# A two-layer hybrid decoder on eight cores: other slots and engines for the weight conversion, and mixer and FFN steps interleaved 86 to 38

## The chip, the cores and the metric

The program runs on all 8 cores of one Trainium2 chip. Each core computes one of the 8 sequences of the batch (2048 tokens of width 1024) with the same weights, and no core talks to another. The metric is device time in microseconds of the slowest core.

## The reference

Two layers, each a token mixer, a gated MLP and a per-layer embedding, with residual additions, and a last RMSNorm:

```python
for i in range(DEPTH):                                   # DEPTH = 2
    z = rmsnorm(x, norm_mix_gain[i]) @ w_in[i]           # 1024 -> 3072
    a_u, a_gate, b_q, b_f, b_v, b_g, c_b, c_c, c_v = split(z)
    y_a = rglru_group(...)       # width-4 causal conv, two gates, linear recurrence, head norm (384 wide)
    y_b = hgrn2_group(...)       # gated recurrence with an outer-product state, chunks of 64 (384 wide)
    y_c = shortconv_group(...)   # b * conv3(c * v), head norm (256 wide)
    x = x + concat(y_a, y_b, y_c) @ w_out[i]
    # conv_ffn: up-projection 1024 -> 2*2816, causal width-3 conv, silu(g) * u, down-projection
    x = x + conv_ffn(rmsnorm(x, norm_ffn_gain[i]), ffn_w_up[i], ffn_conv_w[i], ffn_w_down[i])
    x = x + sigmoid(x @ ple_w_gate[i]) * (p[i] @ ple_w_proj[i])
return rmsnorm(x, final_norm_gain)
```

## The kernel before

**Tiles and stages.** The residual lies in SBUF, features on partitions (`x_res`, 8 chunks of 128 x 2048). Tokens go in 4 tiles of 512 per layer. `stage_M(l, i)` (L463) is the mixer of a tile, `stage_F(l, i)` (L720) its MLP and embedding; both are Python generators that yield after a step of work. The main loop (L827) takes the 8 (layer, tile) pairs in order and in stage k lets `interleave` (L817) emit mixer tile k and FFN tile k-1 by turns: one step of the mixer, one of the FFN, until one is used up, then the rest of the other alone. Stage 0 has only a mixer, stage 8 only an FFN, and the last norm and the output follow. Every engine runs its instructions strictly in the order in which they were emitted.

**Mixer steps** (69 yields): the norm; ten steps of the input projection with two output chunks of 128 each (L480 to L531), the last four chunks together with the first short conv; 4 for the two short conv chunks (L533 to L548); 5 for each of three RG-LRU chunks (L550 to L601: conv on DVE, two gate matmuls with two sigmoids and two exponentials on ACT, logarithm and exponential on ACT, scan on DVE, head norm); 7 for each of three HGRN2 chunks (L604 to L665: logarithm, scan, exponentials, products on DVE, then matmuls `kdT` and scores, mask product `Pm` on DVE at L655, matmul into `po` at L662); 8 state chunks (L666); 6 for three norms (L689); 4 for the output projection (L705).

**FFN steps** (37 yields): the norm; 22 up-steps (L727 to L759); 8 steps of the down-projection (L760 to L771), which only add into `x_res` on DVE; the load of `p` with its transposes; 4 steps for the gate and one for the embedding product (L772 to L815). An up-step has two halves, gate and up: 8 matmuls into one of the two banks `accF`; on ACT the copy of the two tokens carried over (L737), the eviction to `pre` (L739) and the carry for the next tile (L741); on DVE the conv (L744, twice L748). Then ACT's Silu of the gate half (L754) and DVE's product (L756).

**Weights.** They come as f32 and are used as bf16. `conv_emit(l)` (L340) converts the next weight group of a layer (60 per layer, mostly of two units of 128 x 1024): SP loads a unit into one of two staging buffers `wst`, an engine casts it into one of two buffers `cvt` (layer 0: POOL, ACT and DVE by turns; layer 1: POOL), and POOL's queue stores it to the DRAM scratch `wscr`. Every use of a group, in each of the four tiles, loads it from `wscr` on SP into one of four slots `wbf`; `w_next` (L390) keeps these loads up to three groups ahead, in the recorded order of use, and `issue` (L378) emits, ahead of such a load, the conversions up to that group, in layer 0 up to three groups further. One group of layer 1 is converted with every third weight load from the 60th on (L402); what is left is converted at once when layer 1's first weights are asked for (L382, L408). Casts stand in their engine's program order, ahead of the matmuls for whose weights `w_next` is called.

The lines that the prediction's steps touch:

```python
ce = ("pool", "act", "dve")[t % 3] if l == 0 else "pool"                  # L358
conv_upto(0, min(g + 3, 58))                                              # L381
if l2 == 0 and n_layers > 1 and q2 >= 59 and q2 % 3 == 0: conv_emit(1)    # L402
```

## Time and profile before

| | |
|---|---|
| median of two runs | 3143.5 us (3126.24 and 3160.77) |
| profiled execution | 3126.24 us, span of its slowest core 3125.2 us |
| spans of the 8 cores | 3102.4 to 3125.2 us |
| busy, of the span | PE 64%, PE weight load 29%, DVE 49%, ACT 42%, POOL 9% |
| moved by DMA | 421.80 MB, mean 135 GB/s |

No engine is busy for two thirds of the span. The page's shares are averages over stages that differ: the first four stages convert weights beside the computation, the others do not. So the stages are looked at one at a time, cut where PE begins the first input-projection matmul of a mixer tile. A row of a window gives the stretch (from the span's start), its length, the busy time of each engine in it with the number of instructions, the TensorE clock granted as a share of full speed, the busy share of the DMA engines (1.03 is all of them) and what they moved; the windows of stages below are k = 1, 2, 3, 4 and 7.

### The profile page before, as it was taken

How to read it: one execution, taken by the hardware profiler on the slowest of the kernel's cores; microseconds unless marked ns; L12 is line 12 of the kernel's file. 1: busy time of each engine (PE TensorE's matmuls, PEld its weight loads, DVE VectorE, ACT ScalarE, POOL GpSimd, SP SyncE). 2: the span in 40 equal slices, each digit the busy share in tenths (PEclk: the TensorE clock that was granted, in tenths of full speed). 3: DMA queues.
4: the chain of work that ended last, by engine and by line, in shares of the span. 5: the costliest groups of instructions: out<-in, count | busy, mean ns of one | idle time of the engine just before them, and what ended most of it. 6: DMA issues, size and time to landing. Idle time of an engine off the chain costs nothing.

```text
span 3125.2 us, 33683 instructions; the slowest of 8 cores (3102.4 to 3125.2 us)
## 1 busy us (share of the span) xinstructions
PE 2011.4 (64%) x9174; PEld 891.6 (29%) x9328; DVE 1542.0 (49%) x2722; ACT 1324.7 (42%) x2576; POOL 291.5 (9%) x401
## 2 busy tenths in 40 slices
PE   3151684444785759675396759675976678576785
PEld 3020231111342324222142324232432234232333
DVE  1114555513566357644356455654565456635824
ACT  1134355412456326542255426543555245633423
POOL 0210022121121202112400000000000000000000
PEclk6575797866798869786698869886997779886996
DMA  6760387575383738555642314221331223131332
GB/s 190 212 209 0 111 277 231 178 220 168 121 264 113 217 93 246 161 170 167 197 164 67 102 43 132 89 82 60 109 108 60 95 75 122 62 114 48 111 105 108
DMA packets 276392, 421.80 MB, mean 135 GB/s; under 512 B 15888, under 2 KB 197136, under 8 KB 276208
## 3 DMA queue, kind: packets, MB, share of 16 engines
q1 hardware_dynamic: 258224, 362.60, 37.7%
q0 software_dynamic: 17984, 57.03, 4.6%
q8 instruction: 80, 1.31, 0.2%
q14 instruction: 104, 0.85, 0.1%
HBM read 354.16 MB, written 65.40 MB: 134 GB/s over the span
## 4 chain that ended last, share of the span: by engine, by line
PE 36%; DVE 19%; DMA 16%; ACT 15%; issue 11%; POOL 1%; DVEq 1%; SPq 0%; ACTq 0%; another core or an unknown queue 0%; POOLq 0%
PE ps_accF L276 20%; PE ps_accM L276 14%; DMA wscr<-sb_cvt 9%; DVE sb_t16F L748 5%; DMA sb_wst<-w_up 2%; ACT L754 1%; DMA sb_io<-p 1%; ACT sb_t16F L754 1%; POOL sb_cvt L363 1%; DVE sb_t32F L810 1%; DVE sb_t32M L557 1%; PE ps_po L276 1%; DVE sb_t16F L744 1%; DMA sb_wbf<-wscr 1%; ACT sb_t16F L739 1%
## 5 line engine op out<-in xcount | busy, mean ns | idle before, releaser
L276 PE MATMUL ps_accF<-sb_hyF,sb_wbf 128*128 128x512 bf16 x3264 | 864.8, 420 | 183.1 <-ACT sb_t16F L737 94.8
L748 DVE SCALAR_TENSOR_TENSOR sb_t16F<-sb_t16F,sb_par 128x512 bf16<-128x512 bf16 x704 | 550.4, 782 | 74.8 <-DVE sb_t16F L748 0.9
L276 PEld LDWEIGHTS ps_accF<-sb_hyF,sb_wbf 128*128 128x128 bf16 x3328 | 344.0, 105 | 629.7 <-issue 333.4
L276 PE MATMUL ps_accM<-sb_hyM,sb_wbf 128*128 128x512 bf16 x1816 | 455.0, 406 | 92.1 <-DMA sb_wbf<-wscr 47.8
L276 PE MATMUL ps_accF<-sb_a_buf,sb_wbf 128*128 128x512 bf16 x1383 | 337.1, 402 | 57.4 <-DMA sb_wbf<-wscr 31.2
L744 DVE TENSOR_SCALAR sb_t16F<-sb_t16F,sb_par 128x512 bf16<-128x512 bf16 x352 | 128.0, 364 | 327.6 <-ACT sb_fcar L741 324.1
L276 PEld LDWEIGHTS ps_accM<-sb_hyM,sb_wbf 128*128 128x128 bf16 x1856 | 189.5, 103 | 341.2 <-issue 151.0
L739 ACT ACTIVATE sb_t16F<-ps_accF 128x512 bf16<-128x512 f32 x352 | 210.3, 597 | 153.0 <-PE ps_accF L276 124.5
L363 POOL CAST sb_cvt<-sb_wst 128x1024 bf16<-128x1024 f32 (+1 forms) x159 | 162.3, 1021 | 743.2 <-DMA sb_wst<-w_up 325.7
L276 PEld LDWEIGHTS ps_accF<-sb_a_buf,sb_wbf 128*128 128x128 bf16 x1408 | 143.0, 102 | 247.0 <-issue 104.6
L276 PE MATMUL ps_accM<-sb_t16M,sb_cbf 128*128 128x512 bf16 x49 | 26.3, 538 | 252.7 <-ACT sb_t16M L436 197.6
L365 POOL DMA_DIRECT2D wscr<-sb_cvt x238 | 129.2, 543 | 530.4 <-ACT sb_cvt L360 162.6
L754 ACT ACTIVATE sb_t16F<-sb_t16F 128x512 bf16<-128x512 bf16 x176 | 110.8, 630 | 150.4 <-DVE sb_t16F L748 149.4
L363 DVE CAST sb_cvt<-sb_wst 128x1024 bf16<-128x1024 f32 (+1 forms) x39 | 25.0, 641 | 255.7 <-DMA wscr<-sb_cvt 183.3
L754 ACT ACT_TABLE_LOAD x85 | 109.1, 1283 | 89.1 <-DVE sb_t16F L748 87.8
L360 ACT ACTIVATE sb_cvt<-sb_wst 128x1024 bf16<-128x1024 f32 (+1 forms) x40 | 40.0, 1000 | 242.4 <-DMA wscr<-sb_cvt 195.8
L769 DVE TENSOR_TENSOR sb_x_res<-sb_x_res,ps_accF 128x512 f32<-128x512 f32 x64 | 43.8, 685 | 154.3 <-PE ps_accF L276 154.3
L276 PEld LDWEIGHTS ps_accM<-sb_t16M,sb_cbf 128*128 128x128 bf16 x64 | 6.6, 103 | 327.1 <-issue 327.1
L276 PE MATMUL ps_accM<-sb_t16M,sb_onesD 128*128 128x512 bf16 x93 | 35.8, 458 | 91.9 <-ACT sb_t16M L424 80.6
L756 DVE TENSOR_TENSOR sb_a_buf<-sb_t16F 128x512 bf16<-128x512 bf16 x176 | 77.0, 437 | 26.9 <-ACT sb_t16F L754 13.4
L655 DVE TENSOR_TENSOR sb_Pm<-ps_accM,sb_cbf 128x512 bf16<-128x512 f32 x48 | 33.2, 691 | 105.8 <-PE ps_accM L276 105.8
L715 DVE TENSOR_TENSOR sb_x_res<-sb_x_res,ps_accM 128x512 f32<-128x512 f32 x64 | 44.0, 687 | 83.3 <-PE ps_accM L276 75.0
(127 smaller groups left out, 2214.8 us busy)
## 6 DMA issues: line engine op xcount, KB each, us to landing
sb_wbf<-wscr SPq DMA_DIRECT2D x344, 512.0 KB, 3.6
wscr<-sb_cvt POOLq DMA_DIRECT2D x204, 256.0 KB, 5.4
sb_wst<-w_up SPq DMA_DIRECT2D x88, 512.0 KB, 6.8
sb_wbf<-wscr SPq DMA_DIRECT2D x128, 352.0 KB, 3.6
sb_wst<-w_in SPq DMA_DIRECT2D x48, 512.0 KB, 5.9
sb_wst<-w_down SPq DMA_DIRECT2D x32, 512.0 KB, 4.7
sb_io<-x SPq DMA_DIRECT2D x16, 512.0 KB, 3.6
sb_wst<-w_out SPq DMA_DIRECT2D x16, 512.0 KB, 6.2
```

The source lines that it names most:

```text
L276: S.op("pe", lambda e: e.matmul(out, lhsT, rhs, start=start, stop=stop, skip_group_check=skip), r=r, w=w, signal=signal)
L360: S.op("act", lambda e, s_=s_, c_=c_, n=n: e.activation(out=cvt[c_][:, 0:n], in_=wst[s_][:, 0:n], func=AF.Copy), r=[wst_b[s_]], w=[cvt_b[c_]])
L363: S.op(ce, lambda e, s_=s_, c_=c_, n=n: e.tensor_copy(out=cvt[c_][:, 0:n], in_=wst[s_][:, 0:n]), r=[wst_b[s_]], w=[cvt_b[c_]])
L365: S.dma(("cvo", c_), lambda e, c_=c_, off=off, n=n, g=g: e.dma_start(out=wscr[l, g, :, off:off + n], in_=cvt[c_][:, 0:n]), r=[cvt_b[c_]], ...
L655: S.op("dve", lambda e, h=h, psc=psc: e.tensor_tensor(out=Pm[:, h, :, :], in0=psc[:].rearrange("p (j t) -> p j t", j=4), in1=mask_b.unsque ...
L715: S.op("dve", lambda e, xs=xs, pst=pst: e.tensor_tensor(out=xs, in0=xs, in1=pst[:], op=ALU.add), r=[pst_b, xb_[n][i]], w=[xb_[n][i]])
L739: S.op("act", lambda e, pre=pre, pst=pst: e.activation(out=pre[:, 2:TT + 2], in_=pst[:], func=AF.Copy), r=[pst_b], w=[preb])
L744: S.op("dve", lambda e, pre=pre, cv=cv, ci=ci: e.tensor_scalar(out=cv[:, 0:TT], in0=pre[:, 2:TT + 2], scalar1=pc(l, "ffn_cw", 44 * 2 + ci) ...
L748: S.op("dve", lambda e, pre=pre, cv=cv, ci=ci, tap=tap: e.scalar_tensor_tensor(out=cv[:, 0:TT], in0=pre[:, tap:tap + TT], scalar=pc(l, "ff ...
L754: S.op("act", lambda e, gc=gc, sgt=sgt: e.activation(out=sgt[:, 0:TT], in_=gc[:, 0:TT], func=AF.Silu), r=[gcb], w=[sgtb])
L756: S.op("dve", lambda e, sgt=sgt, uc=uc, j=j: e.tensor_tensor(out=a_buf[:, j, :], in0=sgt[:, 0:TT], in1=uc[:, 0:TT], op=ALU.mult), r=[sgtb, ...
L769: S.op("dve", lambda e, xs=xs, pst=pst: e.tensor_tensor(out=xs, in0=xs, in1=pst[:], op=ALU.add), r=[pst_b, xb_[n][i]], w=[xb_[n][i]])
```

## The change

It has four parts. The conversion of layer 0 may use the two `io` buffers as two more staging buffers, runs up to five groups ahead instead of three, and its casts go to ACT, DVE, POOL, ACT, DVE by turns. The conversion of layer 1 begins when layer 0's is complete, goes on with every second weight load instead of every third, and a third of its casts goes to ACT. The carry of the FFN conv (L741) is copied from `pre` in SBUF instead of from the PSUM bank. And `interleave` no longer takes turns one to one: it takes a mixer step as long as mixer steps times 38 are not more than FFN steps times 86, else an FFN step.

```diff
--- before.py
+++ after.py
@@ -336,6 +336,12 @@
     scr_b = [[[Buf(f"scr{l}_{g}_{u}") for u in range(2)] for g in range(NGRP)] for l in range(n_layers)]
     conv_order = list(range(12)) + [G_GATES] + list(range(12, 59))
     cvs = {"n": [0] * n_layers, "tot": 0}
+    S.newsem(("cvj", 0))
+    S.newsem(("cvj", 1))
+    stg_slots = [(wst[0], wst_b[0], ("cvi", 0)), (wst[1], wst_b[1], ("cvi", 1))]
+    stg_slots0 = [(wst[0], wst_b[0], ("cvi", 0)), (wst[1], wst_b[1], ("cvi", 1)),
+                  (io[0], io_b[0], "io0"), (io[1], io_b[1], "io1")]
+    cvt_slots = [(cvt[0], cvt_b[0], ("cvo", 0)), (cvt[1], cvt_b[1], ("cvo", 1))]
 
     def conv_emit(l):
         idx = cvs["n"][l]
@@ -347,24 +353,27 @@
         for ui, (src, k, off, n) in enumerate(units):
             t = cvs["tot"]
             cvs["tot"] += 1
-            s_, c_ = t % NSTG, t % NCVT
+            sl_ = stg_slots0 if l == 0 else stg_slots
+            st_t, st_b, st_sem = sl_[t % len(sl_)]
+            cv_t, cv_b, cv_sem = cvt_slots[t % len(cvt_slots)]
+            inq = "sp"
             if k is None:
-                S.dma(("cvi", s_), lambda e, s_=s_, src=src, n=n: e.dma_start(out=wst[s_][:, 0:n], in_=src),
-                      w=[wst_b[s_]])
+                S.dma(st_sem, lambda e, st_t=st_t, src=src, n=n: e.dma_start(out=st_t[:, 0:n], in_=src),
+                      w=[st_b], q=inq)
             else:
-                S.dma(("cvi", s_), lambda e, s_=s_, src=src, n=n, k=k: e.dma_start(
-                    out=wst[s_][:, 0:n].rearrange("p (k n) -> p k n", k=k),
-                    in_=src.rearrange("(k p) n -> p k n", p=128)), w=[wst_b[s_]])
-            ce = ("pool", "act", "dve")[t % 3] if l == 0 else "pool"
+                S.dma(st_sem, lambda e, st_t=st_t, src=src, n=n, k=k: e.dma_start(
+                    out=st_t[:, 0:n].rearrange("p (k n) -> p k n", k=k),
+                    in_=src.rearrange("(k p) n -> p k n", p=128)), w=[st_b], q=inq)
+            ce = ("act", "dve", "pool", "act", "dve")[t % 5] if l == 0 else ("pool", "pool", "act")[t % 3]
             if ce == "act":
-                S.op("act", lambda e, s_=s_, c_=c_, n=n: e.activation(out=cvt[c_][:, 0:n], in_=wst[s_][:, 0:n], func=AF.Copy),
-                     r=[wst_b[s_]], w=[cvt_b[c_]])
+                S.op("act", lambda e, st_t=st_t, cv_t=cv_t, n=n: e.activation(out=cv_t[:, 0:n], in_=st_t[:, 0:n], func=AF.Copy),
+                     r=[st_b], w=[cv_b])
             else:
-                S.op(ce, lambda e, s_=s_, c_=c_, n=n: e.tensor_copy(out=cvt[c_][:, 0:n], in_=wst[s_][:, 0:n]),
-                     r=[wst_b[s_]], w=[cvt_b[c_]])
-            S.dma(("cvo", c_), lambda e, c_=c_, off=off, n=n, g=g: e.dma_start(out=wscr[l, g, :, off:off + n],
-                                                                             in_=cvt[c_][:, 0:n]),
-                  r=[cvt_b[c_]], w=[scr_b[l][g][ui]], q="pool")
+                S.op(ce, lambda e, st_t=st_t, cv_t=cv_t, n=n: e.tensor_copy(out=cv_t[:, 0:n], in_=st_t[:, 0:n]),
+                     r=[st_b], w=[cv_b])
+            S.dma(cv_sem, lambda e, cv_t=cv_t, off=off, n=n, g=g: e.dma_start(out=wscr[l, g, :, off:off + n],
+                                                                            in_=cv_t[:, 0:n]),
+                  r=[cv_b], w=[scr_b[l][g][ui]], q="pool")
         return True
 
     def conv_upto(l, g):
@@ -378,7 +387,7 @@
     def issue(l, g, qi):
         conv_upto(l, min(g, 58) if l > 0 else g)
         if l == 0 and g < 58:
-            conv_upto(0, min(g + 3, 58))
+            conv_upto(0, min(g + 5, 58))
         if l > 0:
             while conv_emit(l):
                 pass
@@ -399,7 +408,7 @@
                 q2 = ws["issued"]
                 l2, g2 = stream[q2]
                 issue(l2, g2, q2)
-                if l2 == 0 and n_layers > 1 and q2 >= 59 and q2 % 3 == 0:
+                if l2 == 0 and n_layers > 1 and cvs["n"][0] >= NGRP and q2 >= 59 and q2 % 2 == 0:
                     conv_emit(1)
                 ws["issued"] += 1
         sl = qi % NW
@@ -738,8 +747,8 @@
                      r=[fcar_b[ci]], w=[preb])
                 S.op("act", lambda e, pre=pre, pst=pst: e.activation(out=pre[:, 2:TT + 2], in_=pst[:], func=AF.Copy),
                      r=[pst_b], w=[preb])
-                S.op("act", lambda e, pst=pst, ci=ci: e.activation(out=fcar[:, ci, :], in_=pst[:, TT - 2:TT], func=AF.Copy),
-                     r=[pst_b], w=[fcar_b[ci]])
+                S.op("act", lambda e, pre=pre, ci=ci: e.activation(out=fcar[:, ci, :], in_=pre[:, TT:TT + 2], func=AF.Copy),
+                     r=[preb], w=[fcar_b[ci]])
                 cv, cvb = t16F.get()
                 S.op("dve", lambda e, pre=pre, cv=cv, ci=ci: e.tensor_scalar(
                     out=cv[:, 0:TT], in0=pre[:, 2:TT + 2], scalar1=pc(l, "ffn_cw", 44 * 2 + ci), scalar2=None,
@@ -814,14 +823,23 @@
                  r=[tmb, xb_[n][i]], w=[xb_[n][i]])
         yield
 
+    MY, FY = 86, 38
+
     def interleave(ga, gb):
-        gens = [g for g in (ga, gb) if g is not None]
-        while gens:
-            for g in list(gens):
+        pa = pb = 0
+        while ga is not None or gb is not None:
+            if gb is None or (ga is not None and pa * FY <= pb * MY):
                 try:
-                    next(g)
+                    next(ga)
+                    pa += 1
                 except StopIteration:
-                    gens.remove(g)
+                    ga = None
+            else:
+                try:
+                    next(gb)
+                    pb += 1
+                except StopIteration:
+                    gb = None
 
     tiles = [(l, i) for l in range(n_layers) for i in range(NT)]
     for k in range(len(tiles) + 1):
```

## Rows read from the trace of the kernel before

**Rows 1.** Windows by stage: us, busy PE PEld DVE ACT POOL, clock, DMA, GB/s.

```profile
370.00:830.00 460.00, 256.27 (x1110) 108.14 (x1127) 200.70 (x349) 180.90 (x335) 86.91 (x129) 0.77 0.65 200
830.00:1177.00 347.00, 244.69 (x1116) 106.04 (x1135) 195.87 (x325) 157.71 (x311) 65.51 (x78) 0.82 0.54 169
1177.00:1562.00 385.00, 241.16 (x1109) 104.67 (x1126) 203.60 (x344) 158.41 (x311) 100.07 (x134) 0.78 0.63 190
1562.00:1889.00 327.00, 237.83 (x1111) 104.77 (x1130) 172.26 (x313) 156.22 (x307) 1.58 (x2) 0.84 0.29 95
...
2546.00:2876.00 330.00, 238.02 (x1113) 104.52 (x1131) 180.80 (x326) 155.07 (x304) 0.00 (x0) 0.84 0.27 88
```

**Rows 2.** Windows by part of stage 5, the same columns.

```profile
1889.00:1966.00 77.00, 75.40 (x409) 36.84 (x417) 46.98 (x81) 46.26 (x103) 0.00 (x0) 0.99 0.43 138
1966.00:2067.00 101.00, 59.26 (x205) 22.99 (x208) 62.45 (x104) 58.99 (x124) 0.00 (x0) 0.83 0.20 66
2067.00:2112.00 45.00, 40.85 (x177) 17.74 (x178) 20.44 (x32) 15.68 (x22) 0.00 (x0) 0.96 0.37 120
2112.00:2151.00 39.00, 25.72 (x106) 10.05 (x108) 15.06 (x24) 15.14 (x24) 0.00 (x0) 0.80 0.32 103
2151.00:2217.00 66.00, 36.32 (x218) 17.01 (x221) 34.10 (x86) 21.55 (x37) 0.00 (x0) 0.63 0.11 36
```

**Rows 3.** Windows inside the last of these parts, the mixer alone.

```profile
2170.00:2194.00 24.00, 10.16 (x93) 5.31 (x89) 13.62 (x54) 9.60 (x17) 0.00 (x0) 0.50 0.01 1
2194.00:2209.00 15.00, 14.95 (x63) 6.41 (x62) 5.45 (x8) 0.83 (x2) 0.00 (x0) 0.89 0.33 106
```

**Rows 4.** Timeline of stage 8, the FFN alone: start, duration, instruction.

```profile
2892.36 0.43 DVE L756 TENSOR_TENSOR sb_a_buf<-sb_t16F 128x512 bf16<-128x512 bf16 x1
...
2896.84 0.42 DVE L756 TENSOR_TENSOR sb_a_buf<-sb_t16F 128x512 bf16<-128x512 bf16 x1
```

**Rows 5.** Windows of stage 0, the mixer alone: short convs, RG-LRU, HGRN2.

```profile
216.00:231.00 15.00, 1.17 (x2) 0.21 (x2) 6.98 (x11) 5.58 (x9) 1.84 (x2) 0.50 0.58 197
231.00:290.00 59.00, 4.79 (x9) 0.72 (x9) 20.94 (x31) 27.60 (x39) 0.00 (x0) 0.50 0.00 0
290.00:318.00 28.00, 8.21 (x59) 5.29 (x60) 15.82 (x25) 7.78 (x12) 0.00 (x0) 0.50 0.00 1
```

**Rows 6.** Timeline of stage 5, RG-LRU with up-steps; in brackets idle before, releaser.

```profile
2001.24 0.54 DVE L552 TENSOR_SCALAR sb_t32M<-sb_au,sb_par 128x512 f32<-128x512 bf16 x1
...
2015.16 0.35 DVE L744 TENSOR_SCALAR sb_t16F<-sb_t16F,sb_par 128x512 bf16<-128x512 bf16 x1 [4.53 <-ACT sb_fcar L741]
...
2017.30 1.28 ACT L754 ACT_TABLE_LOAD   x1 [1.34 <-DVE sb_t16F L748]
...
2018.59 0.63 ACT L754 ACTIVATE sb_t16F<-sb_t16F 128x512 bf16<-128x512 bf16 x1
...
2044.91 0.54 DVE L552 TENSOR_SCALAR sb_t32M<-sb_au,sb_par 128x512 f32<-128x512 bf16 x1
```

**Rows 7.** Line group of ACT in stage 5: count, busy, mean ns, idle before.

```profile
L754 ACT ACT_TABLE_LOAD x12 | 15.4, 1283 | 10.8 <-DVE sb_t16F L748 10.8
```

**Rows 8.** Line group of ACT's casts in the whole span, with releasers.

```profile
L360 ACT ACTIVATE sb_cvt<-sb_wst 128x1024 bf16<-128x1024 f32 (+1 forms) x40 | 40.0, 1000 | 242.4 <-DMA wscr<-sb_cvt 195.8 <-DMA sb_wst<-w_up 33.1 <-DMA sb_wst<-w_in 10.4
```

**Rows 9.** Windows by part of stage 1.

```profile
370.00:500.00 130.00, 98.28 (x464) 44.76 (x471) 67.23 (x106) 61.92 (x130) 24.59 (x36) 0.89 0.85 257
500.00:600.00 100.00, 49.27 (x169) 18.87 (x172) 66.14 (x107) 60.13 (x116) 17.64 (x28) 0.81 0.59 185
600.00:720.00 120.00, 47.18 (x155) 17.73 (x158) 19.39 (x31) 21.24 (x27) 31.96 (x49) 0.70 0.71 219
```

**Rows 10.** Timeline ahead of stage 4: its first input-projection matmuls.

```profile
1562.76 3.56 PE L276 MATMUL ps_accM<-sb_hyM,sb_wbf 128*128 128x512 bf16 x9 [39.59 <-DMA sb_wbf<-wscr]
```

**Rows 11.** Window with the highest DMA rate, in stage 2.

```profile
880.00:900.00 20.00, 19.84 (x119) 10.14 (x119) 14.35 (x23) 11.32 (x30) 6.96 (x8) 1.00 1.03 320
```

**Rows 12.** Line group of the carry copy in the whole span.

```profile
L741 ACT ACTIVATE sb_fcar<-ps_accF 128x2 bf16<-128x2 f32 x352 | 58.8, 167 | 0.0
```

## Prediction

> **What bounds the kernel now.** I read the stage windows first, then one stage cut into parts, then the order of time inside a part, then the line groups and waits of the conversion. "Stage k" is mixer tile k beside FFN tile k-1; I cut at the first input-projection matmul.
>
> The stages differ [rows 1]: 460, 347 and 385 us for k = 1, 2, 3, which also convert weights, and 327 to 330 us for each of the four clean ones, k = 4 to 7. A clean stage has five parts [rows 2]: 77 us, input projection beside ten FFN up-steps, PE busy 75 of 77; 101 us, twelve up-steps beside short conv and RG-LRU, no engine over 62%; 45 us, down-projection; 39 us, the per-layer embedding; 66 us, the mixer's rest alone. That rest is what another order could cover: the rest of HGRN2, 24 us of state chunks and norms with PE busy 10, 15 of output projection [rows 3], and 8 to the next matmul.
>
> The 101 us part decides. There neither DVE nor ACT is full, yet adding work beside work saves nothing:
> - The FFN alone repeats an up-step every 4.48 us (same DVE instruction, one step on) [rows 4]; 22 steps, one pattern.
> - The mixer alone in stage 0: 15 us for the short convs, 59 for three RG-LRU chunks (19.7 each), 28 for three HGRN2 chunks [rows 5].
> - Five up-steps interleaved with the five mixer steps of one RG-LRU chunk take 2044.91 - 2001.24 = 43.7 us [rows 6]. The sum of both alone is 5 x 4.48 + 19.7 = 42.1. Overlap: none.
>
> The reason is in the same rows. DVE stands 4.53 us before an L744 until ACT has evicted, because ACT, in program order, first ran a mixer step's table loads, sigmoids and exponentials; ACT then stands 1.34 us at L754 for DVE. The two hand a chain to and fro, so the sum, not the larger, is the time. Real overlap exists only where one partner is pure PE work: input and down-projection.
>
> **Part 1, the interleave.** A mixer stage has 69 yields, not the 86 of MY; an FFN stage 37. With 86:38 about 2.26 mixer steps go per FFN step, so the mixer ends with the last down-projection step and the embedding part has no partner. Counting out the order of one stage:
> - Input projection meets only four up-steps: 12 + 4 weight groups of 16 matmuls. The old part ran 12 + 10 groups in 77 us [rows 2], 3.5 each, so 16 x 3.5 = 56.
> - The other 18 up-steps meet all short conv, RG-LRU and HGRN2. By the no-overlap reading: 18 x 4.48 + 15 + 59 + 28 = 183 us. One thing is new: in two of three HGRN2 chunks the up-step's matmuls stand in PE's order behind the third step, whose matmuls (L662) wait for a DVE multiply (L655), which itself queues behind the previous up-step's conv. FFN matmul, eviction and conv then start late: followed, about 27 us per chunk with three up-steps, where the sum is 9.3 + 13.4 = 22.7. I add 12 for the three chunks: 195. Bounds: 183, and 207 if it is twice that. Below 183 lies the first rival.
> - Down-projection: 176 matmuls, 11 times 16, at the same 3.5 us 38; output projection 15 [rows 3]; of the 24 us of chunks and norms about 12 stay exposed (every second chunk waits for the state of the one before; one norm stalls PE about 4 us), with 3 more for two chunks ahead of it. Sum 68, bounds 60 and 77.
> - Embedding alone: 39 [rows 2], less 2 because its input load now runs beside the last output-projection group: 37.
> - Start of the next stage: 8, less about 3, since its first squares can run while PE waits for DVE in the embedding: 5.
>
> Clean stage: 56 + 195 + 68 + 37 + 5 = 361 against 328, so +33; from the bounds +10 to +55. What was covered before (seven mixer steps under the down-projection, one HGRN2 chunk under the embedding, six more up-steps under the input projection) is worth more than the tail that gets covered.
>
> More switches between FFN and mixer functions also mean more table loads: L754's Silu alone loads 12 times in this stage [rows 7], all lines 30; the new order gives about 41 by my count. A load to its ACTIVATE takes 2018.59 - 2017.30 = 1.29 us [rows 6], and those loads are inside the hand-followed 195. The Trainium skill, "ScalarE: Activation LUTs", section "What ACT_TABLE_LOAD costs", adds a drain of about 1.38 us to each switch, 2.66 in all. By that an estimate of 11 x 1.38 = 15 us more per stage would come on top; these rows show no such gap.
>
> **Part 2, layer-0 conversion.** Staging slots go from two to four (the io buffers), lookahead from 3 to 5 groups, casts from thirds to ACT 2/5, DVE 2/5, POOL 1/5. The two bf16 output slots stay. ACT stood 195.8 us ahead of its casts for the store that frees such a slot and 43.5 for a load [rows 8]: the added slots loosen the smaller wait. Stage 1 lost 460 - 328 = 132 us: 130 - 77 = 53 in the input projection, 120 - 45 = 75 in the down-projection [rows 9], the rest after. In the new order the input projection meets half as many converted groups (+15 to +27), the long middle part takes most of the stream and hid it before (100 us [rows 9] against 101); its 29 ACT and DVE casts add up to 25, I take 10. The down-projection has about 26 units left, against 37 in 120 us: 26 x 3.2 = 84 against 68, +16. With 5 after, +52 (30 to 80). Stage 1: 361 + 52 = 413 against 460, -47. Stage 0: two more groups to convert against faster loads, 0 (-10 to +15).
>
> **Part 3, layer-1 conversion.** Every second weight group instead of every third, not before layer 0 is done, a third of the casts on ACT. By my count all is done within stages 2 and 3, about 29 groups each, so the flush that lets PE stand 39.6 us before stage 4 [rows 10] is gone. Price: 20 groups, POOL only, cost 347 - 328 = 19 us in stage 2. Now 29, denser where they hurt: in the 56 us of input projection 16 weight groups (8.4 MB) and 8 converted ones (1.6 MB each with the store) are 21 MB, at the 320 GB/s of the fullest slice [rows 11] 66 us, +10; the down-projection about the same; 19 ACT casts of 1.0 us each, some waiting for their load in ACT's order, ahead of evictions for which PE waits. I take +40 per stage (26, as before per group, to 60). Stage 2: 401 against 347, +54. Stage 3: 401 against 385, +16.
>
> The Trainium skill, "DMA: Bandwidth & Descriptors", section "Specifications", gives about 358 GB/s of HBM per core; by that the same 21 MB would take an estimated 59 us, +3 instead of +10. No slice here reaches it.
>
> **Part 4, fcar.** L741 reads the SBUF copy, not PSUM: the bank comes free one copy (0.167 us [rows 12]) sooner, and L741 now waits for the end of L739. Both lie in the 1.34 us in which ACT waits for DVE [rows 6]; if that cover were gone and the wait as long as the copy, it would be 352 x 0.167 = 59 us. I take 0.
>
> **Sum.** Stages 4 to 7: 4 x 33 = 132, less 3 for those of 329 and 330. 129 - 47 + 54 + 16 + 0 = +152. On the profiled execution (3126.2 us; span 3125.2; the faster of the two runs, whose median is 3143.5): 3278, say 3280.
>
> **Rivals.**
> - A, faster: the middle part overlaps after all. Mixer steps in a row let ACT run ahead of DVE, and DVE's own work bounds. DVE busy there: less than 4.48 an up-step, 80, and 44 for the mixer [rows 5]: 124 us. Halfway between 124 and 195 is 160: stage 326, total 3280 - 7 x 35 = 3035. It decides from 173 us down (total even); below 167 it is 2% faster. For it: idle on both engines. Against: the 43.7 us.
> - B, no change: no PE-order penalty (-12 x 7 = -84), layer-1 conversion at its old price per group (-28), stage 1 hidden to +20 (-32): 3136.
> - C, much slower: ACT casts wait as they did, 242 us idle for 40 casts, 6 us each [rows 8]. Forty of layer 1 at 6 us, 240 instead of the 80 taken: 3440.
> - D, a drain behind every table load: 15 x 7 = 105 us: 3385. That gap is absent in [rows 6]; it is the skill page's rule above.
>
> **Chances.** Forecast (3200 to 3380) 0.50, A 0.22, B 0.17, C 0.08, D 0.03. A measurement of this kernel tells about 2% from no change: under 3081 is faster, over 3206 slower. Faster 0.22, same 0.18, slower 0.60. The forecast's own range is 3200 to 3380; for 8 in 10 I reach into A and C: 3040 to 3400.
>
> **What would show it.** Clean stages of 350 to 375 us with no mixer tail; a middle part near 195 with DVE idle before L744 for ACT as often as now; PE before the first matmul of stage 4 without the 39.6 us; stage 1 near 413; stages 2 and 3 near 400 with DMA at its ceiling in the first 60 us. I am wrong if the middle part is under 170, or if stages 4 to 7 are not longer than 330.

## The result and the profile after

The changed kernel takes 1.114 times as long as the kernel before on the same chips, 95% interval 1.109 to 1.119; the medians are 3483.8 us and 3132.8. In some executions, half of the changed kernel's among them, the cores of one die have a lower granted clock and take longer, so ratios and medians here leave those out, and stages are read on cores while their die kept its clock. Forecast was slower, at 3280. The direction was right; but the difference is 351 us, the forecast had 152, and its range ended at 3400.

The stages of the changed kernel are read on core 2, which lasts 3476.8 us: 352 more than core 6 of before (3125.2). The parts of stage 5 are read on core 6.

**By stage.** Windows of the changed kernel on core 2, k = 1 to 5, cut as in [rows 1] at the first input-projection matmul; the same columns (us, busy PE PEld DVE ACT POOL, clock, DMA, GB/s):

```profile
379.05:848.72 469.67, 263.65 (x1131) 108.41 (x1130) 195.93 (x352) 207.03 (x353) 68.95 (x109) 0.76 0.61 189
848.72:1285.45 436.73, 257.56 (x1132) 107.52 (x1131) 195.15 (x324) 195.22 (x338) 71.84 (x95) 0.79 0.54 169
1285.45:1723.54 438.09, 260.18 (x1131) 107.61 (x1130) 186.09 (x337) 190.32 (x336) 58.94 (x83) 0.78 0.43 139
1723.54:2098.85 375.31, 245.06 (x1132) 104.67 (x1131) 178.17 (x323) 177.05 (x319) 0.00 (x0) 0.80 0.24 78
2098.85:2474.96 376.11, 243.59 (x1132) 104.73 (x1130) 178.28 (x324) 177.00 (x319) 0.00 (x0) 0.81 0.24 77
```

| stage | before | forecast | after |
|---|---|---|---|
| 1 | 461 | 413 | 470 |
| 2 | 346 | 401 | 437 |
| 3 | 387 | 401 | 438 |
| clean (4 to 6) | 326 to 330 | 361 | 375 to 376 |

A clean stage, which converts nothing, lost 48 us instead of 33. Stage 1, which should have gained 47, lost 9. Stage 0 lost 9 as well (379 against 370), where 0 was taken.

**By part of stage 5.** On core 6, the same columns; the parts are input projection, short convs, RG-LRU, HGRN2, down-projection with chunks, norms and output projection, embedding, start of the next stage:

```profile
2097.40:2154.60 57.20, 56.59 (x325) 28.38 (x329) 23.19 (x40) 31.21 (x58) 0.00 (x0) 0.98 0.41 138
2154.60:2179.00 24.40, 14.04 (x45) 5.31 (x44) 15.39 (x26) 12.77 (x25) 0.00 (x0) 0.72 0.19 65
2179.00:2275.40 96.40, 38.75 (x125) 14.32 (x125) 49.27 (x81) 57.80 (x99) 0.00 (x0) 0.68 0.12 39
2275.40:2355.00 79.60, 40.43 (x203) 18.73 (x206) 50.68 (x88) 44.27 (x87) 0.00 (x0) 0.76 0.16 52
2355.00:2430.00 75.00, 61.80 (x314) 27.33 (x321) 24.05 (x70) 8.69 (x13) 0.00 (x0) 0.91 0.31 99
2430.00:2467.00 37.00, 26.59 (x93) 10.22 (x95) 10.79 (x17) 15.59 (x27) 0.00 (x0) 0.79 0.32 110
2467.00:2475.70 8.70, 5.13 (x13) 1.01 (x10) 4.82 (x8) 6.82 (x12) 0.00 (x0) 0.73 0.07 29
```

Input projection 57 (forecast 56), middle 24 + 96 + 80 = 200 (195), tail 75 (68), embedding 37 (37), start 9 (5). Every part is at or over its term, and the misses add to 17 (15 on core 2). In the middle no engine is busy for two thirds of a part: 200 us against 183 for the same work done alone [rows 4, 5].

**Inside RG-LRU.** Timeline of the same stage and core, DVE first, then ACT (start, duration, instruction, idle before and releaser in brackets). L561 begins a chunk:

```profile
2178.99 0.54 DVE L561 TENSOR_SCALAR sb_t32M<-sb_au,sb_par 128x512 f32<-128x512 bf16 x1
...
2207.75 0.55 DVE L561 TENSOR_SCALAR sb_t32M<-sb_au,sb_par 128x512 f32<-128x512 bf16 x1
...
2224.39 0.35 DVE L753 TENSOR_SCALAR sb_t16F<-sb_t16F,sb_par 128x512 bf16<-128x512 bf16 x1 [7.16 <-ACT sb_t16F L748]
...
2243.98 0.54 DVE L561 TENSOR_SCALAR sb_t32M<-sb_au,sb_par 128x512 f32<-128x512 bf16 x1
...
2189.18 1.27 ACT L581 ACTIVATE sb_t32M<-ps_accM,sb_par 128x512 f32<-128x512 f32 x2
2190.47 1.28 ACT L587 ACT_TABLE_LOAD   x1
2191.76 0.72 ACT L587 ACTIVATE sb_t32M<-sb_t32M,sb_der 128x512 f32<-128x512 f32 x1
```

A chunk with two up-steps takes 2207.75 - 2178.99 = 28.8 us; alone they are 19.7 + 2 x 4.48 = 28.7. The next, with three, takes 36.2 against 33.1, and in it DVE stands 7.16 us for an eviction that ACT runs after a mixer step. Over the whole middle DVE stands 12 times, 35.6 us, ahead of that line (L753) for ACT; in the 101 us part of before it was 12 times and 21.2 us ahead of the same operation (L744). So the no-overlap reading of [rows 6] holds in the new order too.

### The profile page after: what moved, and what is told of

Read it like the earlier page. It is cut to its first block, busy times and chain, and to the rows that moved or that the text cites. A ratio compares the mean times of both kernels' runs of the same rounds, so it can differ in the third digit from the quotient of the medians.

```text
span 3532.3 us, 33988 instructions; the slowest of 8 cores (3469.8 to 3532.3 us)
## 1 busy us (share of the span) xinstructions
PE 2176.3 (62%) x9328; PEld 922.7 (26%) x9328; DVE 1521.9 (43%) x2730; ACT 1509.5 (43%) x2694; POOL 235.0 (7%) x345
## 4 chain that ended last, share of the span: by engine, by line
PE 37%; ACT 19%; DVE 18%; DMA 13%; issue 10%; POOL 1%; DVEq 1%; SPq 1%; ACTq 0%; POOLq 0%
PE ps_accF L276 23%; PE ps_accM L276 12%; DMA wscr<-sb_cvt 6%; DVE sb_t16F L757 5%; ACT L763 2%; ACT sb_t16F L763 2%; ACT L423 2%; DVE sb_t32M L566 2%; DMA sb_io<-p 1%; ACT sb_t16F L748 1%; DVE sb_t16F L753 1%; DMA sb_wst<-w_up 1%; ACT sb_t32M L423 1%; PE ps_po L276 1%; DVE sb_t32F L819 1%
## 5 line engine op out<-in xcount | busy, mean ns | idle before, releaser
L276 PE MATMUL ps_accF<-sb_hyF,sb_wbf 128*128 128x512 bf16 x3328 | 954.6, 451 | 77.3 <-ACT sb_t16F L748 47.6
L757 DVE SCALAR_TENSOR_TENSOR sb_t16F<-sb_t16F,sb_par 128x512 bf16<-128x512 bf16 x704 | 537.8, 764 | 75.4 <-DVE sb_t16F L757 1.8
L276 PE MATMUL ps_accM<-sb_hyM,sb_wbf 128*128 128x512 bf16 x1856 | 467.1, 413 | 113.8 <-DVE sb_hyM L710 32.5
L276 PEld LDWEIGHTS ps_accF<-sb_hyF,sb_wbf 128*128 128x128 bf16 x3328 | 366.3, 112 | 647.6 <-issue 467.7
L276 PE MATMUL ps_accF<-sb_a_buf,sb_wbf 128*128 128x512 bf16 x1408 | 387.7, 442 | 1.7 <-DMA sb_wbf<-wscr 1.6
L753 DVE TENSOR_SCALAR sb_t16F<-sb_t16F,sb_par 128x512 bf16<-128x512 bf16 x352 | 126.8, 360 | 478.1 <-ACT sb_t16F L748 477.6
L369 ACT ACTIVATE sb_cvt<-sb_wst 128x1024 bf16<-128x1024 f32 (+2 forms) x64 | 61.8, 966 | 350.0 <-DMA wscr<-sb_cvt 157.7
L276 PEld LDWEIGHTS ps_accF<-sb_a_buf,sb_wbf 128*128 128x128 bf16 x1408 | 153.6, 111 | 218.8 <-issue 140.7
L778 DVE TENSOR_TENSOR sb_x_res<-sb_x_res,ps_accF 128x512 f32<-128x512 f32 x64 | 44.0, 687 | 298.8 <-PE ps_accF L276 298.8
L819 DVE TENSOR_TENSOR sb_t32F<-sb_a_buf,ps_accF 128x512 f32<-128x512 bf16 x64 | 43.6, 681 | 238.6 <-PE ps_accF L276 238.6
L372 POOL CAST sb_cvt<-sb_wst 128x1024 bf16<-128x1024 f32 (+1 forms) x91 | 94.1, 1034 | 399.8 <-DMA sb_wst<-w_down 134.6
L276 PE MATMUL ps_po<-sb_Pm,sb_vtok 128*64 128x128 bf16 x192 | 27.8, 295 | 109.2 <-DVE sb_Pm L664 109.2
```

Source lines behind the costliest of these rows:

```text
L276: S.op("pe", lambda e: e.matmul(out, lhsT, rhs, start=start, stop=stop, skip_group_check=skip), r=r, w=w, signal=signal)
L369: S.op("act", lambda e, st_t=st_t, cv_t=cv_t, n=n: e.activation(out=cv_t[:, 0:n], in_=st_t[:, 0:n], func=AF.Copy), r=[st_b], w=[cv_b])
L372: S.op(ce, lambda e, st_t=st_t, cv_t=cv_t, n=n: e.tensor_copy(out=cv_t[:, 0:n], in_=st_t[:, 0:n]), r=[st_b], w=[cv_b])
L753: S.op("dve", lambda e, pre=pre, cv=cv, ci=ci: e.tensor_scalar(out=cv[:, 0:TT], in0=pre[:, 2:TT + 2], scalar1=pc(l, "ffn_cw", 44 * 2 + ci) ...
L757: S.op("dve", lambda e, pre=pre, cv=cv, ci=ci, tap=tap: e.scalar_tensor_tensor(out=cv[:, 0:TT], in0=pre[:, tap:tap + TT], scalar=pc(l, "ff ...
L778: S.op("dve", lambda e, xs=xs, pst=pst: e.tensor_tensor(out=xs, in0=xs, in1=pst[:], op=ALU.add), r=[pst_b, xb_[n][i]], w=[xb_[n][i]])
```

## The experiments

Two things were to be separated first: the order of the steps and the conversion. All times are of kernels beside the kernel before on the same chip; stage lengths are read on core 6, as those of before, unless it is said otherwise.

**Only the interleave.** The new `interleave` in the kernel before:

```diff
+    MY, FY = 86, 38
-            for g in list(gens):
+            if gb is None or (ga is not None and pa * FY <= pb * MY):
```

> The kernel before with the 86:38 order and nothing else of the change. Theory 1 (the order makes the loss: mixer steps and up-steps that both use ACT and DVE add up instead of overlapping): a clean stage takes 378 us as in the changed kernel, 48 more than before, over seven stages about +336, so 3440 to 3480. Theory 2 (the conversion makes most of the loss: casts in ACT's order, denser layer-1 groups): clean stages still 330, total under 3200.

Measured: 1.112 times before (1.102 to 1.121), median 3474.1. Windows of stages 1, 2, 3 and 5:

```profile
361.01:841.35 480.34, 258.02 (x1111) 108.36 (x1132) 200.76 (x349) 192.26 (x343) 92.44 (x133) 0.76 0.61 194
841.35:1235.20 393.85, 245.43 (x1110) 105.34 (x1130) 191.63 (x325) 170.72 (x319) 59.64 (x74) 0.81 0.46 148
1235.20:1698.54 463.34, 244.85 (x1110) 105.69 (x1131) 201.40 (x346) 172.22 (x321) 100.49 (x134) 0.75 0.51 158
2076.18:2451.55 375.37, 242.94 (x1110) 104.92 (x1130) 178.14 (x324) 170.74 (x319) 0.00 (x0) 0.82 0.23 77
```

The clean stage is 375, as in the changed kernel, and the span grew by 338 us (3463.3 against 3125.2). The order makes the loss. PE is busy for 243 us there against 238, so by that estimate longer matmuls, at a lower granted clock, are some 5 of the 47.

**Everything but the interleave.**

```diff
-            if gb is None or (ga is not None and pa * FY <= pb * MY):
+            for g in list(gens):     # one mixer step, one FFN step
```

> The changed kernel with the old order, one mixer step and one FFN step by turns; what is left of the change is the conversion and the carry. Theory 1: clean stages 328, total within 3100 to 3180; stages 2 and 3 are 20 to 70 longer than before without the standstill ahead of stage 4, stage 1 shorter. Theory 2: 3350 or more.

Measured: 1.011 (1.005 to 1.016), median 3157.2. Windows of stages 1 to 4:

```profile
378.31:806.69 428.38, 248.97 (x1112) 106.51 (x1131) 202.48 (x353) 193.47 (x343) 70.10 (x109) 0.78 0.68 208
806.69:1210.16 403.47, 256.51 (x1112) 107.81 (x1130) 190.20 (x323) 183.01 (x329) 74.29 (x98) 0.79 0.59 184
1210.16:1585.38 375.22, 244.63 (x1113) 105.10 (x1130) 189.80 (x337) 176.14 (x325) 57.23 (x80) 0.82 0.51 158
1585.38:1915.86 330.48, 239.52 (x1113) 105.30 (x1131) 178.77 (x323) 163.86 (x309) 0.00 (x0) 0.84 0.25 88
```

The line group of ACT's casts in its stage 2 (count, busy, mean ns, idle before and releasers):

```profile
L369 ACT ACTIVATE sb_cvt<-sb_wst 128x1024 bf16<-128x1024 f32 (+1 forms) x20 | 20.8, 1042 | 97.9 <-DMA sb_wst<-w_up 52.7 <-DMA wscr<-sb_cvt 30.3 <-DMA sb_wst<-w_in 9.4
```

Against before: stage 0 +9, stage 1 -33, stage 2 +58, stage 3 -12, clean stages 0 (so the carry copy costs nothing, as taken). The span grew by 27 us, that of the order alone by 338: together 365, close to the 352 of the whole change. Over a clean stage the three stages carry 100, 75 and 47; the forecast had 52, 40 and 40. And 20 casts on ACT stand 98 us, 4.9 each, mostly for their loads.

**No interleave at all.** Kernel before, mixer tile and then FFN tile:

```diff
-        while gens:
-            for g in list(gens):
+        for g in (ga, gb):
+            if g is not None:
+                for _ in g:
+                    pass
```

> The kernel before with the mixer tile and the FFN tile of a stage emitted one after the other, no interleave at all. By the parts that the trace shows alone, a clean stage is 42 (input projection) + 15 + 59 + 28 (short conv, RG-LRU, HGRN2) + 24 + 15 (chunks and norms, output projection) + 99 + 38 + 37 (22 up-steps, down-projection, embedding) + 8 = 365 us. Theory 1 (up-steps beside RG-LRU and HGRN2 gain nothing): about 365, and so shorter than the 378 of the 86:38 order; total 3350 to 3420. Rival (any interleave gains something, 86:38 only less than one to one): a clean stage over 378, total over 3460.

Measured: 1.138 (1.132 to 1.144). Window from one embedding product to the next, a clean stage:

```profile
2161.30:2536.90 375.60, 235.18 (x1112) 101.77 (x1130) 177.88 (x323) 138.40 (x294) 0.00 (x0) 0.79 0.23 77
```

376 us, where the parts alone summed to 365, and the 86:38 order takes 375 to 378: it gains nothing over no interleave. One to one is 48 us shorter; by the sums of the parts alone an estimated 10 of that come from the input projection with ten up-steps, 20 from the mixer steps under the down-projection and 6 from those under the embedding. The expectation that no interleave would be shorter than 86:38 was wrong, by about the 10 us by which the sum was short; the total was over the 3420 expected, and the surplus over 86:38 arises by the end of stage 1, where the first embedding product (L810) starts at 902.0 us against 822.3.

**Where the conversion costs.** First, layer 1's casts on POOL alone, at the new rate:

```diff
-            ce = (...) if l == 0 else ("pool", "pool", "act")[t % 3]
+            ce = (...) if l == 0 else "pool"
```

> The conversion-only kernel (old order) with all casts of layer 1 on POOL, still with every second weight load. There stages 2 and 3 take 403 and 375 us, 75 and 47 over a clean one; 20 and 16 casts stand on ACT, which is idle 98 and 68 us ahead of them, mostly for their loads. Theory (an ACT cast stands in ACT's order until its load has landed, and the evictions behind it wait): stage 2 falls to 350 to 370, stage 3 to 340 to 358, total 3070 to 3110. Rival (the denser rate and its DMA traffic cost it): both stages stay within 10 us, total 3145 to 3165.

Measured: 0.994 of before (0.992 to 0.996). Windows of stages 2 and 3:

```profile
810.52:1175.48 364.96, 243.96 (x1112) 105.26 (x1130) 201.19 (x323) 163.98 (x309) 94.10 (x116) 0.82 0.64 202
1175.48:1530.74 355.26, 243.15 (x1113) 104.96 (x1130) 195.00 (x338) 163.78 (x309) 73.61 (x98) 0.83 0.54 168
```

403 to 365 and 375 to 355: 58 us for 36 casts that ACT no longer runs, 1.6 each, of which 1.0 is the cast itself. DMA moved more per second than in the conversion-only kernel, not less (202 against 184 GB/s in stage 2), so its rate was not what held the stages there. Second, all casts on POOL:

```diff
-            ce = ("act", "dve", "pool", "act", "dve")[t % 5] if l == 0 else ("pool", "pool", "act")[t % 3]
+            ce = "pool"
```

> The conversion-only kernel with every cast, of both layers, on POOL. Layer 1's casts there alone brought stages 2 and 3 from 403 and 375 to 365 and 355. Stage 1 stayed at 432, 104 over a clean one, with 34 casts on ACT and 29 on DVE, and four output slots did not shorten it. Theory (casts that stand in ACT's and DVE's order cost it there too): stage 1 falls to 360 to 390, total 3040 to 3080. Rival (in stage 1 the loads from DRAM set the pace, 208 GB/s and 0.68 of the DMA engines over the whole stage): stage 1 at 420 to 450, stage 0 up to 20 longer, as one engine casts; total 3105 to 3150.

Measured: 0.979 (0.975 to 0.982). Window of stage 1 on core 4, then lines of the chain of waits in it (start, duration, what):

```profile
349.82:760.42 410.60, 257.46 (x1131) 107.12 (x1130) 205.74 (x325) 163.95 (x309) 130.37 (x169) 0.79 0.70 216
```

```profile
561.02 5.87 DMA wscr<-sb_cvt
567.01 1.18 POOL sb_cvt L372
568.72 5.11 DMA wscr<-sb_cvt
```

Stage 1 came to 411 (432 on core 4 with the casts of the change), between the two expectations: casts on ACT and DVE cost some 20 there, and 82 over a clean stage are left. Stage 0 came to 350 against 366, where the rival had it longer; stages 2 and 3 to 368 and 355. From 489 to 575 us of stage 1 the chain is store after store of a converted unit, 4.6 to 6.2 us each, with a cast on POOL between two. Third, two staging and four output slots instead of four and two, for both layers:

```diff
-    NSTG, NCVT, NW = 2, 2, 4
+    NSTG, NCVT, NW = 0, 4, 4
-    stg_slots0 = [(wst[0], ...), (wst[1], ...), (io[0], ...), (io[1], ...)]
+    stg_slots = [(io[0], io_b[0], "io0"), (io[1], io_b[1], "io1")]
```

> The conversion-only kernel with the two additional slots given to the output side: two staging buffers (the io buffers, the wst ones are gone) and four cvt buffers instead of four and two. In the conversion-only kernel ACT and DVE are idle 95 and 73 us in stage 1 ahead of casts, waiting for the store that frees a cvt slot. Theory (the output slot, not the staging slot, is what a cast waits for): stage 1 falls from 428 to 400 or less, and stages 2 and 3 a little. Rival (the loads or the DMA rate set stage 1): stage 1 at 420 to 450, the idle time ahead of the casts moves to their loads.

Measured: 1.008 (1.006 to 1.010), and stage 1 as long as with the slots the other way round:

```profile
368.92:797.72 428.80, 255.78 (x1112) 108.23 (x1131) 201.72 (x353) 193.27 (x343) 70.37 (x109) 0.78 0.67 207
```

The theory of the output slot alone falls: two slots short at the load end cost as much as two short at the store end. As the rival had it, the idle time moved: ACT stands 110 us ahead of its casts in stage 1, nearly all for loads, where it stood 119 with the slots the other way round, 95 of them for stores. Four and four weren't tried, so what is left of stage 1 is told by the chain only.

**Why up-steps and mixer steps don't overlap.** If program order ties the chains, emitting the parts of an up-step in different turns should free them (shortened; the FFN's six buffers `t16F` are also divided into four for the evictions and two, and the gate's conv is kept in `a_buf`):

```diff
+        for j in range(FC + 2):         # matmuls and evictions of j,
+            if 2 <= j: up_silu(j - 2)   # convs of j - 1,
+            ...                         # Silu and product of j - 2
```

> The kernel before, one to one as before, with the up-steps pipelined by hand: step j emits the matmuls and evictions of j, the convs of j-1, and Silu and product of j-2, so that DVE and ACT have finished inputs for their next FFN instruction. Theory (program order makes the chains add up; DVE is idle ahead of L744 for an eviction queued behind mixer work): the 101 us part falls towards DVE's own sum, 12 x 4.2 plus 24 of the mixer, 75 to 85; a clean stage 303 to 313, total 2980 to 3050. Rival (something else than emission order keeps them from overlapping): clean stages 322 to 332.

> The kernel before with the 86:38 order and the same pipelined up-steps. Without them the middle part (18 up-steps beside short conv, RG-LRU and HGRN2) takes 200 us and a clean stage 376, as long as with no interleave at all (375). Theory: the middle falls towards DVE's own sum, 18 x 4.2 + 44 = 120, at worst 150, the clean stage to 300 to 330, total 3000 to 3180, so the order gains several times as much from it as the one to one order. Rival (86:38 loses by what it leaves uncovered in the tail, not by chains): clean stage 360 or more.

Measured: one to one 0.996 (0.994 to 0.998), clean stage 327 to 328 as before; 86:38 1.077 (1.075 to 1.079), clean stage 359, 16 less than without. The window of the one to one kernel, where its waits went (timeline of ACT, then DVE), and the window of the other:

```profile
1862.52:2190.07 327.55, 238.57 (x1113) 104.30 (x1131) 176.78 (x322) 154.34 (x306) 0.00 (x0) 0.83 0.26 89
```

```profile
2014.14 0.21 ACT L561 ACTIVATE sb_au<-sb_au 128x3 bf16<-128x3 bf16 x1 [6.04 <-DVE sb_t32M L558]
...
2024.61 0.42 DVE L768 TENSOR_TENSOR sb_a_buf<-sb_a_buf,sb_t16F 128x512 bf16<-128x512 bf16 x1 [4.75 <-ACT sb_preF L737]
```

```profile
2029.09:2388.41 359.32, 243.50 (x1110) 104.98 (x1130) 175.87 (x322) 168.81 (x317) 0.00 (x0) 0.84 0.23 81
```

ACT now stands 6 us for the mixer's conv, which DVE runs behind FFN convs; FFN evictions queue behind that. The wait moved to the mixer's side. So the mixer was cut too, with the yield between conv and copy (shortened; RG-LRU's other yields and those of the short conv moved likewise):

```diff
+            yield                       # between L558 and L561
-            yield                       # and no longer behind L564
+            fin = headnorm_to_y(l, u, ub_, c)
+            yield
+            fin()                       # the head norm's last DVE operation, a turn later
```

> The pipelined up-steps in the one to one order, and the mixer's short conv and RG-LRU cut at other places: the yield stands between the DVE conv and the ACT copy that reads it, and the last DVE operation of a head norm is emitted one turn later. With the up-steps alone pipelined the clean stage stayed 327; the waits had moved: ACT stood 6.0 us ahead of L561 and 2.9 us ahead of L437 for the mixer's DVE operations, queued behind FFN convs, and PE for the evictions behind them. Theory (program order: both streams must have finished inputs at every turn): the part with short conv and RG-LRU falls from about 95 to 70 to 80, clean stage 300 to 312. Rival (the part is set by what ACT and PE have to do there, at the lower TensorE clock, whatever the order): clean stage 320 or more.

Measured: 0.989 (0.986 to 0.992); clean stages 321 to 325. A chunk with five up-steps takes 37.7 us instead of 43.7, and DVE is busy for 26.5 of it. Window of that chunk, and the longest waits in it (us in total, times, longest):

```profile
1989.40:2027.07 37.67, 23.08 (x85) 9.15 (x87) 26.47 (x45) 23.61 (x46) 0.00 (x0) 0.86 0.15 52
```

```profile
DVE sb_a_buf L774 <- ACT sb_preF L743: 7.9, 3, 4.1
PE ps_accF L277 <- ACT sb_preF L743: 7.1, 2, 4.8
```

PE's wait for an eviction could come from the FFN having only two PSUM banks. One bank was moved from the mixer to the FFN, with both streams pipelined and in the kernel before:

```diff
-    accM = Banks("accM", 3)
-    accF = Banks("accF", 2)
+    accM = Banks("accM", 2)
+    accF = Banks("accF", 3)
```

> The kernel with both streams pipelined by hand, and one PSUM bank moved from the mixer's pool (three to two) to the FFN's (two to three). With both streams pipelined one RG-LRU chunk with five up-steps still takes 37.7 us (43.7 before, 42.1 for both alone, DVE busy for about 29 of it); PE stands up to 4.8 us ahead of an up-step's matmuls for ACT's carry copy and eviction, DVE 4.1 us for the same eviction. Theory (two banks are one up-step: its matmuls can't run ahead of ACT, so ACT's mixer step and PE's matmuls follow one another): chunk 31 to 34, clean stage 300 to 312, total 2960 to 3020. Rival (ACT and DVE alone set the chunk, at their order): clean stage within 5 of 322, total 3070 to 3100; worse if the mixer misses its bank.

> The kernel before with the same bank moved and nothing else. Theory as in the run beside it, without pipelined streams: the matmuls of the next gate half can run one half ahead, up to 4 us a step where PE waits for L737, but convs, Silu and product still alternate: clean stage 318 to 326. Rival: 328 within 4, total within 1% of before.

Measured: 0.987 (0.985 to 0.989) and 1.002 (0.998 to 1.007); clean stages 321 and 326 to 331. The bank is not it. So emission order is part of the cause, 6 of the 44 us of a chunk; what makes up the other 11 over DVE's busy time was not settled, and whether the fewer buffers of the pipelined form cost some of the gain was not tried.

**An order by engine.** All up-steps over the first 11 mixer steps, which need PE alone, and the rest of the FFN under short conv, RG-LRU and HGRN2:

```diff
+    def f_target(pa):                   # FFN steps that should be out after pa mixer steps
+        if pa <= 11:
+            return 23.0 * pa / 11
+        if pa <= 51:
+            return 23.0 + 14.0 * (pa - 11) / 40
+        return 99.0
```

> The kernel before with an order that pairs work by the engine it needs: all 22 up-steps over the first 11 mixer steps (norm and input projection, PE alone), down-projection and embedding (mostly PE) over the mixer's short conv, RG-LRU and HGRN2. Theory 1: first part 34 groups of 16 matmuls at 3.5 us, 119; then the mixer's 102 with the down-projection under it, about 105; rest 45; start 8: a clean stage near 277, total 2750 to 2900. Rival (no order gains more than one to one, as ACT and DVE set the end by their own sums): clean stages 315 or more, total over 3030.

Measured: 0.982 (0.976 to 0.987); clean stages 317 to 319. Stage 5 in two windows, cut where the up-steps end, and a slice of the second:

```profile
2190.77:2310.00 119.23, 118.25 (x610) 56.56 (x621) 89.14 (x154) 69.53 (x181) 0.00 (x0) 1.00 0.44 146
2310.00:2508.23 198.23, 123.35 (x503) 49.52 (x510) 89.39 (x168) 77.86 (x124) 0.00 (x0) 0.71 0.17 59
...
2450.00:2470.00 20.00, 8.38 (x63) 4.14 (x65) 10.66 (x39) 9.83 (x17) 0.00 (x0) 0.50 0.00 1
```

The first part took the 119 us it was given, with up-steps and input projection both hidden under PE at full clock. The rest took 198 instead of 158: beside RG-LRU and HGRN2 the waits list 24.5 us of DVE standing for down-projection matmuls, with mixer operations queued behind, and the chunks and norms stay alone at the lower clock. So the 277 us of the theory were missed by 40, and the gain over one to one is 10 us a stage.

Both findings put together, phase order and all casts on POOL, and once more with the embedding beside these chunks:

```diff
-            return 23.0 + 14.0 * (pa - 11) / 40
+            return 23.0 + 9.0 * (pa - 11) / 40
+        if pa <= 63:
+            return 32.0 + 5.0 * (pa - 51) / 12
```

> Two findings put together: the phase order (clean stage 318 against 328 one to one and 376 at 86:38) and the conversion with every cast on POOL (stages 0 to 3 together 1483 against 1586 with the casts of the change). If they are independent: 3047 less about 10 for each of seven stages, 2970 to 3010. Rival: with 22 up-steps in the first 120 us the weights of stage 1 are asked for twice as fast there, conversion falls behind, and stage 1 gives the gain back: stage 1 over 430, total 3030 or more.

> As the kernel with phase order and POOL casts, but the down-projection is spread over short conv, RG-LRU and HGRN2, and the embedding stands beside the mixer's state chunks and norms. In the phase order the last 40 us ahead of the output projection hold chunks and norms alone, at a granted clock of 0.50, and each pair of down-projection steps stood in PE's order ahead of a mixer matmul. Theory (that tail is only uncovered, not bound): clean stage 296 to 308, total 2880 to 2950. Rival (chunks and norms are a chain over DVE and ACT, and the embedding's ACT and DVE work adds to it as up-steps add to RG-LRU): clean stage 314 to 325, total as the other kernel within 40.

Measured: 0.949 (0.947 to 0.952), median 2970.8, and 0.964 (0.962 to 0.966). The first beats both kernels. Its stages 1 and 5, and stage 5 of the second:

```profile
368.66:765.44 396.78, 262.93 (x1131) 108.53 (x1130) 198.97 (x322) 153.18 (x301) 125.33 (x164) 0.79 0.69 216
...
1751.75:2069.08 317.33, 243.44 (x1131) 106.09 (x1130) 178.57 (x323) 153.81 (x302) 0.00 (x0) 0.81 0.27 92
```

```profile
1788.59:2116.26 327.67, 242.33 (x1131) 104.61 (x1130) 178.63 (x323) 148.16 (x298) 0.00 (x0) 0.82 0.27 89
```

Order and casts do not take from each other; together they give more than their sum. On top of the POOL casts the order brings 94 us (3065.2 to 2970.8), where the first expectation had about 70: some 11 in a clean stage, as expected, but stages 2 and 3 together fall from 723 to 669. Why those gain more was not traced. The second kernel is 10 us longer in a clean stage. That fits its rival, one more pair of DVE and ACT chains that does not overlap, but the down-projection was spread otherwise in the same run, and the two were not separated.

## Why the prediction was right and wrong

The mechanism, no overlap in the middle, was right; what failed are terms of the sum. Of the 200 us by which the forecast was short, some 105 are the clean stage's terms, 42 the conversion in stage 1 behind the middle, 43 layer 1's conversion and 9 stage 0.

- **No overlap in the middle: right, and it decided.** 18 up-steps beside the mixer's three groups cost at least both alone. Rivals A (middle 160) and B fall with it: 200 measured. The changed order is as long as no interleave.
- **The count of the new order: right.** Input projection with four up-steps 57 (56), HGRN2 27 a chunk (27 followed: 28.1 and 26.8), no mixer tail, embedding alone 37 (37), table loads 40 in the stage (41), before 30.
- **The terms of the clean stage: too small, by 15 of 48.** The tail of down-projection, chunks and output projection took 75 where 68 was taken and 77 was the upper bound. Its down-projection was priced at full clock, 3.5 us for 16 matmuls, 38 in all, and took 44; for the tail's first 45 us the granted clock was 0.85. The middle took 5 more, in the second and third RG-LRU chunk (36.2 against a sum of 33.1 with three up-steps, 31.4 against 28.7 with two): the PE-order penalty had been given to HGRN2 alone, but in these chunks too PE stands, up to 17.55 us, for the head norm's matmul, and the up-step's matmuls come behind it. The start of the next stage took 9, not 5. Over seven stages that is some 105 us. The rows, of PE in the tail (count, busy, mean ns, idle before) and in the second chunk:

```profile
L276 PE MATMUL ps_accF<-sb_a_buf,sb_wbf 128*128 128x512 bf16 x171 | 44.1, 415 | 0.4 <-issue 0.2
...
2233.77 0.59 PE L276 MATMUL ps_accM<-sb_t16M,sb_cbf 128*128 128x512 bf16 x1 [17.55 <-ACT sb_t16M L445]
```

- **Stage 1's conversion: wrong, 94 over a clean stage where 52 was taken.** The step that failed is what lies behind the middle: "+16" for the down-projection and "5 after". Line rows of core 2, the down-projection's additions into `x_res` (L778) and the embedding's products (L819), first in stage 1, then in stage 5 (ns min, median, max; first and last start):

```profile
L778 DVE TENSOR_TENSOR sb_x_res<-sb_x_res,ps_accF x8: 678/682/687, 677.8 to 769.6; 128x512 f32<-128x512 f32 x8
...
L819 DVE TENSOR_TENSOR sb_t32F<-sb_a_buf,ps_accF x8: 677/678/686, 829.2 to 838.9; 128x512 f32<-128x512 bf16 x8
...
L778 DVE TENSOR_TENSOR sb_x_res<-sb_x_res,ps_accF x8: 686/688/689, 2366.5 to 2428.4; 128x512 f32<-128x512 f32 x8
...
L819 DVE TENSOR_TENSOR sb_t32F<-sb_a_buf,ps_accF x8: 677/679/689, 2456.0 to 2465.7; 128x512 f32<-128x512 bf16 x8
```

  From the first to the last addition stage 1 takes 91.8 us and stage 5 61.9: +30. From there to the first product 59.6 and 27.6: +32. Ahead of the first addition it is 298.8 and 267.7, +31, which is what was taken for input projection and middle (21 and 10).

  The +30: from the first addition to the first product ACT stands 105.8 us and DVE 40.6 ahead of casts, most of it for stores that free an output slot, and from 670 to 770 us 42% of the chain of waits are such stores. In the +32 is work that the prediction had put into stages 2 and 3: layer 1's conversion begins here, as soon as layer 0's is complete. PE stands 8.0 us for weights and 12.1 for `p` (3.7 in stage 5), whose load SP issues behind loads of layer 1, and 9.9 for the gate's sigmoids (0.9 in stage 5), which ACT runs behind two layer-1 casts that wait for their loads; the rest is matmuls at a granted clock of 0.70 instead of 0.88. PE and ACT in stage 1:

```profile
794.54 1.94 PE L788 MATMUL ps_accF<-sb_cst,sb_io 128*128 128x128 f32 x8 [12.06 <-DMA sb_io<-p]
812.32 9.78 PE L276 MATMUL ps_accF<-sb_hyF,sb_wbf 128*128 128x512 bf16 x32 [3.97 <-ACT sb_a_buf L807]
828.07 2.96 PE L276 MATMUL ps_accF<-sb_pT,sb_wbf 128*128 128x512 bf16 x6 [5.97 <-ACT sb_a_buf L807]
...
810.52 1.06 ACT L369 ACTIVATE sb_cvt<-sb_wst 128x1024 bf16<-128x1024 f32 x1 [4.94 <-DMA sb_wst<-w_in]
826.27 1.06 ACT L369 ACTIVATE sb_cvt<-sb_wst 128x1024 bf16<-128x1024 f32 x1 [6.94 <-DMA sb_wst<-w_in]
```

  Of the 80 us by which stage 1's surcharge was to fall (132 to 52), the order brought 27 (480 us with the interleave alone, 105 over its clean stage) and the conversion's part of the change 11 on top (94); in the one to one order that part brought 33.
- **Layer 1: 61 and 62 over a clean stage, 40 each taken.** The 40 were two times 10 for DMA traffic and some 20 for the casts on ACT. The DMA ceiling of the sign was not reached: in the first 60 us of stages 2 and 3 the core moved 223 and 211 GB/s, DMA busy share 0.68 and 0.67, not 320. In the one to one order POOL alone cost 37 and 27, and the casts on ACT 38 and 20 on top, so the first term was too small in both stages and the second in stage 2; in the 86:38 order they were not measured apart. Rival C had a mechanism for the casts, ACT standing in its own order for a load or a store: in stage 2 of the conversion-only kernel 4.9 us of idle time per cast. But that idle time was not all on the path: taking 36 casts off ACT gave 1.6 us each, a quarter of C's price. That C's 3440 is nearest to the measured time is luck.
- **The flush ahead of stage 4 is gone** as forecast: PE begins there without a wait, where it stood 39.6 us [rows 10]. And the carry copy costs nothing (clean stages of the conversion-only kernel 327 to 330).
- **Rival D, a drain behind each table load: wrong.** The sigmoid before one ends at 2189.18 + 1.27 = 2190.45, the load begins at 2190.47 and its ACTIVATE at 2191.76: 1.29 in all. The Trainium skill, "ScalarE: Activation LUTs", section "What ACT_TABLE_LOAD costs", adds a drain of about 1.38 us; no row here shows it.
- **The range was too narrow.** The prediction's own upper bounds (55 for 33 in seven stages, 80 for 52 in stage 1, 60 for 40 twice) add 222 us to 3278, 3500, and the measured 3483.8 lies under that; but the range ended at 3400. The terms missed to the same side, in the same way in all seven stages: work taken as covered, or priced at full clock, was neither.

## What to carry to other kernels

Look at which engines two interleaved steps share before choosing a ratio: here two streams that both alternate between ACT and DVE added up in both ratios tried, and only beside pure PE work was one hidden; pairing by engine (clean stage 317) was worth a little more than cutting the steps finer (321). A cast belongs on an engine with nothing urgent behind it, since it stands there for its load: here POOL alone carried the whole conversion and was faster than three engines (0.979 against 1.011 of before). And a term that repeats in seven stages needs its clock and its bounds taken from the stage it will stand in, as an error there is multiplied.

## What the runs showed of the hardware

- With the work of both streams unchanged (PE busy 235 to 245 us in a clean stage, DVE 172 to 181), the clean stage went from 317 to 376 us by order alone.
- Where chunks and norms run alone the granted clock falls to 0.50, the lower of the two levels (1.2 GHz): PE, waiting for DVE and ACT, is busy for 8.4 of 20 us there. Beside up-steps and input projection, busy 118 of 119 us, it is 1.00.
- ACT's busy time in a clean stage depends on order: 138 us with no interleave, 147 in phase order, 171 at 86:38, and nearly all of the difference is table loads (14, 22 and 40 of them, 1.28 us each).
